# High and low parts of the first output weights and of four mixed blocks, made ahead of attention

### What does this kernel compute?

```python
def mixing_layer(...):
    zx = split_cols(hx @ w_in_l, IN_SIZES)
    zc = split_cols(hc @ w_in_l, IN_SIZES)
    gdn_x, gdn_c = gdn_mixer(...)
    mla_x, mla_c = mla_mixer(...)      # q, k from low-rank norms; rope; softmax(q k) v
    hg_x, hg_c = hgrn_mixer(...)
    y_x = jnp.concatenate([gdn_x, mla_x, hg_x], axis=-1) @ w_out_l
    y_c = jnp.concatenate([gdn_c, mla_c, hg_c], axis=-1) @ w_out_l if want_ctx else None
    return y_x, y_c
```

### What does the change do?

GpSimd splits blocks 0 to 3 as soon as the HGRN's last output is taken, ahead of its copies of the rotated key, and keeps only blocks 6 and 7 for the time after the rotations. ScalarE makes the high part of the first output weights between its copies of the keys and of the queries, into the idle state buffer; VectorE subtracts it between the rotation of the key and those of the queries, instead of GpSimd. The squares of the HGRN's norm move to another area of SBUF, since the high parts of blocks 0 to 3 now lie where they were.

```diff
-            return R[:, 4 if what == "grms" else 6, TOK * (n % 4):TOK * (n % 4 + 1)]
+            return R[:, 4, TOK * (n % 4):TOK * (n % 4 + 1)]
...
-        out_w_high = [R_r[:, 7, 0:2048], w_high[1], w_high[0], w_high[1]]
+        out_w_high = [S_r[:, :, :].rearrange("p a b -> p (a b)"), w_high[1], w_high[0], w_high[1]]
...
# GpSimd, behind its issue of the rope tables
+                lo = lo_of(l)
+
+                def y_parts(b):
+                    link(nc.gpsimd.tensor_copy(y_high[b][:, lo:], Y[:, b, lo:]))
+                    nc.gpsimd.tensor_tensor(Y_r[:, b, lo:], Y[:, b, lo:], y_high[b][:, lo:], ALU.subtract).then_inc(y_parts_early, 1)
+                pool.wait_ge(y_ready, 6 * l + 4)
+                for b in range(4):
+                    y_parts(b)
+                pool.wait_ge(y_parts_early, 6 * l + 4)
                 pool.wait_ge(rope_done, 5 * l + 1)
                 for h in range(H):
                     ins = nc.gpsimd.tensor_copy(KH[64:96, h, :], KR[64:96, :])
                 ins.then_inc(kr_copied, 1)
 
-                lo = lo_of(l)
                 pool.wait_ge(kr_copied, l + 1)
                 pool.wait_ge(rope_done, 5 * (l + 1))
                 pool.wait_ge(y_ready, 6 * (l + 1))
-                for b in (0, 1, 2, 3, 6, 7):
-                    link(nc.gpsimd.tensor_copy(y_high[b][:, lo:], Y[:, b, lo:]))
-                    nc.gpsimd.tensor_tensor(Y_r[:, b, lo:], Y[:, b, lo:], y_high[b][:, lo:], ALU.subtract).then_inc(y_parts_early, 1)
-                    if b == 0:
-                        pool.wait_ge(out_high_ready, 4 * l + 1)
-                        at = slot(l, "out", 0)
-                        nc.gpsimd.tensor_tensor(ring_r[:, at, :], ring[:, at, :], out_w_high[0], ALU.subtract).then_inc(y_parts_early, 1)
+                for b in (6, 7):
+                    y_parts(b)
...
# TensorE, the output product
                     if i == 0:
-                        pe.wait_ge(y_parts_early, 7 * (l + 1))
-                    else:
-                        pe.wait_ge(out_low_ready, 3 * l + i)
+                        pe.wait_ge(y_parts_early, 6 * (l + 1))
+                    pe.wait_ge(out_low_ready, 4 * l + i + 1)
...
# ScalarE
                 for h in range(H):
                     copied(l, "uk", h, af(KH[0:64, h, :], tokens(finished(l, "uk", h))[0:64], ACT.Copy))
+                out_high_part(l, 0)
                 for h in range(H):
                     af(ROT[96:128, h, 0:SEQ], finished(l, "uq", h)[96:128, 512:1024], ACT.Copy)
                     copied(l, "uq", h, af(QH[0:96, h, lo:], tokens(pair(number(UNITS, l, "uq", h)), lo)[0:96], ACT.Copy))
                 for ci in range(NC):
                     copied(l, "vt", ci, af(VT[:, ci, :], finished(l, "vt", ci)[:, 512:768], ACT.Copy))
-                act.wait_ge(rope_done, 5 * (l + 1))
-                out_high_part(l, 0)
...
# VectorE
                 rotate(KR[64:96, CTX:TOK], rows_held[64:96, CTX:TOK], rows_held[96:128, CTX:TOK], KROT[64:96])
+
+                def out_low_part(i):
+                    at = slot(l, "out", i)
+                    dve.wait_ge(out_high_ready, 4 * l + i + 1)
+                    v.tensor_tensor(ring_r[:, at, :], ring[:, at, :], out_w_high[i], ALU.subtract).then_inc(out_low_ready, 1)
+                out_low_part(0)
                 for h in range(H):
                     dve.wait_ge(gemm_evac, number(UNITS, l, "uq", h) + 1)
                     q = QH[64:96, h, CTX:TOK]
...
                 for i in (1, 2, 3):
-                    at = slot(l, "out", i)
-                    dve.wait_ge(out_high_ready, 4 * l + i + 1)
-                    v.tensor_tensor(ring_r[:, at, :], ring[:, at, :], out_w_high[i], ALU.subtract).then_inc(out_low_ready, 1)
+                    out_low_part(i)
```

### Where does the old version spend its time?

The page is one execution under the profiler, slowest core; times in us unless marked ns, Lnnn a source line. Parts: engine busy times, 40 slices in busy tenths (PEclk is TensorE's granted clock), DMA queues, the critical chain, the costliest instruction groups (busy, mean ns, idle before and its releaser), DMA issues.

```text
span 2563.5 us, 34253 instructions
## 1 busy us (share of the span) xinstructions
PE 2413.2 (94%) x14914; PEld 2033.0 (79%) x14914; DVE 1333.5 (52%) x1824; ACT 860.4 (34%) x1197; POOL 229.5 (9%) x188
## 2 busy tenths in 40 slices
PE   6999899999989999999999799999998898999997
PEld 4888797888857678888888587788887756788885
DVE  2688652258654362334333568775228663634444
ACT  4374423210254432122223537343210264322223
POOL 2031510000030020000000003130000030000000
PEclk7999999999999999999999899999998999999998
DMA  8213401222220111122222221421220022233331
GB/s 295 58 50 98 150 1 53 63 66 99 73 99 18 50 50 56 60 66 66 66 66 66 82 58 50 162 86 34 66 83 23 18 99 66 66 99 99 99 97 52
DMA packets 159260, 192.83 MB, mean 75 GB/s; under 512 B 18134, under 2 KB 129080, under 8 KB 158599
## 3 DMA queue, kind: packets, MB, share of 16 engines
q1 hardware_dynamic: 158128, 190.18, 22.9%
q0 software_dynamic: 704, 0.37, 0.2%
q10 hardware_dynamic: 279, 0.09, 0.0%
HBM read 182.19 MB, written 8.44 MB: 74 GB/s over the span
## 4 chain that ended last, share of the span: by engine, by line
PE 81%; DVE 10%; ACT 3%; DMA 2%; issue 2%; SPq 1%; POOL 0%; DVEq 0%; ACTq 0%
PE ps L1187 33%; PE ps L681 18%; PE ps L1156 4%; PE ps L711 3%; PE ps L1028 2%; PE ps L1105 2%; PE ps L888 1%; PE ps L881 1%; DVE region L1960 1%; PE ps L995 1%; PE ps L1173 1%; DMA weights<-in_w_ada 1%; DVE region L1991 1%; PE ps L751 1%; PE ps L668 1%
## 5 line engine op out<-in xcount | busy, mean ns | idle before, releaser
L1187 PE MATMUL ps<-region_r 128*128 128x512 f32 (+1 forms) x1536 | 376.3, 353 | 0.0
L1187 PEld LDWEIGHTS ps<-region_r 128*128 128x128 f32 x1536 | 270.6, 188 | 41.0
L1187 PE MATMUL ps<-region_r,weights_r 128*128 128x512 f32 (+1 forms) x768 | 229.6, 353 | 0.0
L1187 PE MATMUL ps<-modulated_r,region_r 128*128 128x256 f32 (+1 forms) x720 | 215.2, 353 | 0.0
L1187 PE MATMUL ps<-mixed_r,weights_r 128*128 128x256 f32 (+1 forms) x720 | 215.2, 353 | 0.0
L1187 PE MATMUL ps<-mixed_r,region_r 128*128 128x256 f32 (+1 forms) x720 | 215.2, 353 | 0.0
L1641 DVE TENSOR_TENSOR weights_r<-weights,region_r 128x2048 fp32r<-128x2048 f32 x64 | 146.4, 2288 | 118.4 <-ACT region_r L1283 118.4
L681 PE MATMUL ps<-residual_r,weights_r 128*128 128x256 f32 (+1 forms) x576 | 160.5, 347 | 0.0
L1187 PEld LDWEIGHTS ps<-region_r,weights_r 128*128 128x128 f32 x768 | 144.3, 188 | 20.4
L2096 DVE TENSOR_TENSOR region_r<-region 128x768 fp32r<-128x768 f32 (+1 forms) x64 | 52.8, 825 | 205.2 <-ACT region L1581 205.2
L1581 ACT ACTIVATE region<-ps,cst 128x768 f32<-128x768 f32 (+1 forms) x64 | 51.0, 798 | 321.4 <-PE ps L1187 311.3
(11 more groups left out here) (347 smaller groups left out, 4818.5 us busy)
## 6 DMA issues: line engine op xcount, KB each, us to landing
weights<-in_w_mlp SPq DMA_DIRECT2D x64, 1024.0 KB, 5.4
weights<-in_w_ada SPq DMA_DIRECT2D x40, 1024.0 KB, 5.2
weights<-in_w_in SPq DMA_DIRECT2D x34, 1024.0 KB, 5.2
region<-in_w_ada SPq DMA_DIRECT2D x8, 1024.0 KB, 16.7
weights<-in_w_out SPq DMA_DIRECT2D x8, 1024.0 KB, 7.1
x_kept<-residual SPq DMA_DIRECT2D x2, 3072.0 KB, 12.3
region<-decays_kept SPq DMA_DIRECT2D x4, 1536.0 KB, 10.7
residual<-x_kept SPq DMA_DIRECT2D x2, 3072.0 KB, 10.7
```

The costliest lines, as they stand in the source:

```text
L1187: last = mm(dst[:, CTX + a:CTX + b], w[:, k, m], r[:, a:b], start=(k == 0 and r is r_low), stop=(k == KB - 1 and w is low))
```

### How fast was the old version?

| what | before |
|---|---|
| median of 3 executions | 2567.53 us (2562.11 to 2570.1) |
| profiled execution, its own time | 2565.35 us |
| its span in the trace | 2563.5 us |
| PE busy | 2413.2 us (94%) |
| VectorE (DVE) busy | 1333.5 us (52%) |
| ScalarE (ACT) busy | 860.4 us (34%) |
| GpSimd (POOL) busy | 229.5 us (9%) |
| chain that ended last: PE / DVE / ACT | 81% / 10% / 3% |

### What was expected?

The prediction took the path through VectorE's last query rotation into attention as the limit, not PE (94% busy). Added 7.7 us against 5.0 us gained made about 2.7 us slower: 2570 us, range 2563 to 2577.

### Did it help?

The kernel needs nearly the same time, 0.35% more.

| what | before | after |
|---|---|---|
| median | 2566.73 us (2557.12 to 2586.3, 22 runs) | 2575.07 us (2567.31 to 2595.49, 22 runs) |
| ratio | 1 | 1.0035, 95% interval 1.0018 to 1.0051 |
| profiled execution, its span | 2565.35 us, 2563.5 us | 2567.31 us, 2565.5 us |

The kernel became slower by 0.35%, about 9 us (8.3 us between the two medians). The two spans differ by only 2.0 us: the execution profiled after the change is the fastest of its 22. So the traces are compared by the stretches that the change touches, not by their spans.

What follows compares the result with a forecast made beforehand.

Steps and rivals of the forecast that it cites:

- the delay: Ahead of attention: late weights, copy and subtraction hold back the query rotations, 2.2 us first layer, 5.5 us second, 7.7 us added.
- the gain: Attention in both layers: fewer collisions of GpSimd with VectorE and a ScalarE copy out of the way, 5.0 us saved.
- way to a clearly slower kernel: PE's gaps ahead of attention cost granted clock in first scores, GpSimd's late blocks eat most gain: 2578 us; slower 0.18.
- The largest term: First layer's attention: a 3.60 us VectorE scaling no longer meets GpSimd's 4.54 us subtraction, 3.25 us off the path.
- its 1.5 us for the late blocks: During attention, GpSimd's two remaining blocks still collide, taking 1.5 us in all off the saving.

### Why the change made the kernel slower, and where the prediction was short

**The main cause.** The change puts ScalarE's copy of the first output weights ahead of its copies of the queries, in an engine that works in order, and those weights land late: their load goes out behind a 3 MB reload of the residual. ScalarE stood 4.98 us in the first layer and 4.33 us in the second until they had landed, the four query copies stood behind it, and VectorE's subtraction of 2.29 us came next. From the key's rotation to the last query rotation it took 17.6 us instead of 13.1 us and 17.9 us instead of 11.7 us, 10.8 us more in both layers together, and attention waits for that rotation: its first scores begin 0.1 us behind it. With the load issued ahead of the reload and nothing else altered, the two stretches fell to 13.6 and 14.0 us, ScalarE no longer stood in front of the copy, and the kernel came to 0.9987 (0.9964 to 1.0010) of the one before, where the change as it stands gave 1.0035 (1.0018 to 1.0051). That shows the wait for the load as the cause of 8.0 of the 10.8 us.

**The forecast.** It said 2570 us, about 2.7 us more than before (a delay of 7.7 us ahead of attention, a gain of 5.0 us in it), with "within 0.3%" as the likeliest class at 0.72 and "slower" at 0.18. The measured 2575.07 us lies inside the forecast range of 2563 to 2577 us, but the likeliest class was missed: 0.35% is past the bound, although its interval reaches to both sides of it. The direction and the mechanism were right; of the two terms, the delay was put too small and the gain somewhat too large. The forecast's way to a clearly slower kernel, 2578 us by a lost clock in the first scores and late blocks that eat most of the gain, is not what was seen: 4.2 us of the gain came, and most of what the forecast lacks is delay.

**The delay was sized at 7.7 us and measured 10.8 us; this is the step that failed.** The prediction took the time at which the weights are there from the DMA share of a window of 3 us, as if all of the transfers' work came first and then nothing: 0.73 of the window, hence 729.2 us, 2.4 us behind the key's rotation. The copy began 4.8 us behind it (730.89 less 726.09). A mean share over the 16 DMA engines says when most of the bytes are through, not when the last are: after the change it falls from 1.08 to 0.45, then to 0.07 and 0.03, in four windows of 1 us, and the load landed only in that tail, at 730.87 us. The difference of 2.4 us is the whole error in the first layer (a delay of 4.6 us where 2.2 us were forecast); from the copy's start to the last rotation it took 12.8 us in both layers, as forecast. In the second layer the copy was forecast 4.4 us behind the key's rotation and began 5.1 us behind it: 6.2 us of delay against 5.5 us.

The landing stood in the trace of the kernel before, where nothing waited for it yet (SyncE's timeline, and its transfers with the time from issue to landing as the last number):

```profile
717.60 0.42 SPq L527 DMA_DIRECT2D weights<-in_w_out  x1
...
weights<-in_w_out SPq DMA_DIRECT2D x1, 1024.0 KB, 13.7
...
2053.22 0.43 SPq L527 DMA_DIRECT2D weights<-in_w_out  x1
...
weights<-in_w_out SPq DMA_DIRECT2D x1, 1024.0 KB, 12.4
```

That is 731.3 and 2065.6 us, 4.5 and 5.0 us behind the key's rotation, and with these two times the forecast's own sum gives a delay of 10.4 us. The landing is not the same in every trace: the first layer's took 13.7 to 14.1 us behind the reload in three traces and 12.3 us in one, the second's 12.4 or 12.5 us in all four.

The Trainium skill, "DMA: Bandwidth & Descriptors", section "Why a DMA increments its semaphore by 16 and not by 1", says that the engines of one transfer finish independently and that only the full count means that all has landed; the trace is in line with it, with 2.4 us between the end of the bulk, at about 728.5 us, and the landing; which engine came last is not shown.

**The delay reaches attention in full where VectorE has no slack.** In the first layer the queries arrive every 2.58 us and a rotation takes 2.15 us, so before the change VectorE idled 0.46 us between two heads; in the second it ran them back to back. With the load issued ahead of the reload, copy and subtraction cost 0.5 us in the first layer and 2.3 us in the second. There the copy, 1.90 us, and the subtraction, 2.80 us in that trace, put off the first query rotation from 3.1 to 5.4 us behind the key's, and no idle time between the rotations took it back.

**The gain was sized at 5.0 us and measured 4.2 us.** From the first scores to the first output product attention took 64.2 us instead of 67.1 us and 51.3 us instead of 52.7 us. The largest term was right in kind: a VectorE scaling of 3.60 us had stood inside GpSimd's 4.54 us subtraction, and the longest such scaling in the first layer's first steps takes 1.06 us now. With the subtraction left on GpSimd and only its blocks moved, that scaling again took 3.59 us, and ended 0.16 us behind GpSimd's 4.55 us. The Trainium skill, "SBUF — State Buffer", section "SBUF: two separate sides", says that a GpSimd instruction and a VectorE one in a two-port mode or with two SBUF inputs share a pair of ports as an exclusive lock: whichever starts first holds it for its whole instruction, and the other waits. These rows agree, with a scaling that takes 0.35 us undisturbed and ended 0.15 us behind the subtraction. In the first layer the gain fell short by about 1 us (2.9 us against 3.9 us by the prediction's terms, if its 1.5 us for the late blocks are halved between the layers). The granted clock was 0.50, the lower level of 1.2 GHz, from 744 to 754 us after the change, where the kernel before had it from 745 to 751.5 us. TensorE had idled 3.7 us ahead of its first scores after the change; in the kernel before it idled 3.6 us in the collision, and the clock fell within that time. With the load issued ahead of the reload TensorE idled only 1.1 us ahead of its first scores, and the clock was still 0.50 from 742.5 to 752 us, so the longer low stretch is not shown to come from the wait for the load. How much of the missing microsecond is the clock was not separated.

**The early blocks were not the cause.** GpSimd's four blocks behind the HGRN do collide with VectorE's gating of the HGRN's output: first layer, after the change (timeline of VectorE, and the window 690 to 707 us):

```profile
692.17 1.74 DVE L1927 TENSOR_TENSOR mixed<-mixed,region 128x768 f32<-128x768 f32 x1 [5.28 <-ACT region L1263]
...
695.34 2.60 DVE L1927 TENSOR_TENSOR mixed<-mixed,region 128x768 f32<-128x768 f32 x1
...
690.00:707.00 17.00, 17.00 (x99) 15.00 (x98) 7.19 (x4) 4.64 (x7) 10.91 (x7) 1.00 0.18 32
```

Those two took 0.96 and 0.95 us before. But TensorE is busy for all 17.00 us with the projections, and nothing is lost; in the second layer it idled 1.43 us around these blocks, before and after alike. With the four blocks made early and the weights split as before, the kernel took 0.9979 (0.9957 to 1.0001) of its time before; with the weights split early and all six blocks made after the rotations, 1.0034 (1.0010 to 1.0057).

**What is left open.** The traces account for 6.6 us of the 9 us, inside the interval of 4.6 to 13 us. A better estimate by spans was not to be had, since untouched stretches differ from one execution to the next.

### What carries over to other kernels?

An instruction moved to an earlier place in an in-order engine brings its waits along: look up when its input lands, in the kernel as it is, and what was issued ahead of that transfer on its queue. Take a landing from a wait or an issue-to-landing time, not from where the mean DMA share falls; here the trace of the kernel before had it, 2.1 us later than the share suggested in the first layer and 0.6 us in the second. An "idle" gap on an engine is only free if the work put in it can start when the gap does; here the same edit cost 6.6 us on the traced way or nothing there, by the order of two transfers.

### What did the runs show of the hardware?

A stretch of the second layer's HGRN that the change leaves alone ran at a granted clock of 0.72 in one trace and 1.00 in the other; the trace of the changed kernel, 0.2 us ahead of the other as the stretch began, was 4.5 us ahead when the next projections ran (2027.70 against 2032.16). How much of these 4.2 us is the clock was not separated. The same window before and after:

```profile
1954.00:1972.00 18.00, 16.70 (x129) 14.93 (x128) 7.47 (x25) 3.06 (x6) 0.00 (x0) 0.72 0.01 2
```

```profile
1954.00:1972.00 18.00, 16.65 (x165) 14.13 (x164) 10.78 (x29) 3.04 (x6) 0.00 (x0) 1.00 0.01 2
```

So one span against another can hide a difference of this size, which is why stretches were compared here.
